# Expert layer of a hybrid encoder step: gate/up of the next slot issued ahead of the inner turns and the down products

**Profiler page.** The page is one execution under the profiler, slowest core; times in us unless marked ns, Lnnn a source line. Parts: engine busy times, 40 slices in busy tenths (PEclk is TensorE's granted clock), DMA queues, the critical chain, the costliest instruction groups (busy, mean ns, idle before and its releaser), DMA issues. The chain is left out here.

```text
span 1976.0 us, 28235 instructions
## 1 busy us (share of the span) xinstructions
PE 1800.4 (91%) x11545; PEld 1174.6 (59%) x11545; DVE 846.3 (43%) x1510; ACT 425.7 (22%) x823; POOL 168.1 (9%) x222
## 2 busy tenths in 40 slices
PE   6999989999998999999869999899999859999990
PEld 4575565664445688677447788668844435555550
DVE  3928301302007333455234555443366454444447
ACT  4221121004114111112121122301112213333332
POOL 2000000000000000111011111000000002222210
PEclk8999999999999999999979999999999969999995
DMA  9176551021012110201000000111340179787227
GB/s 314 35 104 179 214 167 43 0 48 43 0 36 46 32 33 11 44 22 32 11 23 7 9 13 13 53 41 32 126 156 36 39 271 312 271 285 273 86 76 281
DMA packets 143688, 188.69 MB, mean 95 GB/s; under 512 B 20913, under 2 KB 117801, under 8 KB 140377
## 3 DMA queue, kind: packets, MB, share of 16 engines
q1 hardware_dynamic: 129210, 155.70, 25.5%
q0 software_dynamic: 8112, 28.04, 4.3%
q10 hardware_dynamic: 6240, 3.15, 0.6%
HBM read 158.32 MB, written 27.37 MB: 94 GB/s over the span
## 5 line engine op out<-in xcount | busy, mean ns | idle before, releaser
L3393 PE MATMUL ex_ps<-ex_ring,ex_xt 128*64 x800 | 178.9, 382 | 2.3 <-DVE ex_xt L3487 2.3
L3394 PE MATMUL ex_ps<-ex_lane_in,ex_xt 128*64 128x256 f32 x800 | 178.9, 382 | 0.0
L3393 PEld LDWEIGHTS ex_ps<-ex_ring,ex_xt 128*64 128x64 f32 x800 | 110.5, 138 | 68.0 <-issue 17.8
L459 PE MATMUL fr_ps<-h,fr_w_gate 128*128 128x364 f32 (+1 forms) x384 | 121.8, 476 | 2.1 <-DMA fr_w_gate<-in_w_gate 2.1
L3394 PEld LDWEIGHTS ex_ps<-ex_lane_in,ex_xt 128*64 128x64 f32 x800 | 110.5, 138 | 0.0
L459 PEld LDWEIGHTS fr_ps<-h,fr_w_gate 128*128 128x128 f32 x384 | 72.7, 192 | 52.0 <-issue 8.9
L3413 PE MATMUL ex_ps<-ex_ring,ex_inner_t 128*64 x200 | 91.9, 602 | 6.5 <-issue 6.5
L1767 PE MATMUL cv_ps<-h,late 128*128 128x364 f32 (+1 forms) x288 | 91.7, 481 | 3.0 <-PEq L3561 3.0
L3414 PE MATMUL ex_ps<-ex_lane_down,ex_inner_t 128*64 128x512 f32 x200 | 92.0, 603 | 0.0
L1767 PEld LDWEIGHTS cv_ps<-h,late 128*128 128x128 f32 x288 | 56.1, 196 | 37.7 <-issue 6.7
L2345 PE MATMUL gd_ps<-h,out_w 128*128 128x364 f32 (+1 forms) x192 | 70.0, 499 | 2.0 <-DMA out_w<-in_w_in 2.0
(11 more groups left out here) (662 smaller groups left out, 3280.3 us busy)
## 6 DMA issues: line engine op xcount, KB each, us to landing
fr_y_cols<-in_w_ada SPq DMA_DIRECT2D x8, 2048.0 KB, 8.0
ex_ring<-in_w_exp_gate SPq DMA_DIRECT2D x16, 1024.0 KB
ex_ring<-in_w_exp_up SPq DMA_DIRECT2D x16, 1024.0 KB
ex_ring<-in_w_exp_down SPq DMA_DIRECT2D x16, 1024.0 KB
ex_ring<-ys_dram SPq DMA_DIRECT2D x8, 1024.0 KB, 11.8
mix<-in_x_prompt SPq DMA_DIRECT2D x8, 512.0 KB, 10.8
glu_w_br<-in_w_ada SPq DMA_DIRECT2D x4, 1024.0 KB, 13.9
branch<-in_w_in SPq DMA_DIRECT2D x2, 2048.0 KB, 14.8
```

What stands on the lines that cost most here:

```text
L459: last = nc.tensor.matmul(ps[n][:, 0:width], w_gate[:, j % 2, k], g.h[:, k, at:at + width], start=k == 0, stop=k == KD - 1)
L3393: nc.tensor.matmul(bank[A, 0:FF], xt[:, s % 2, k, A], own, start=k == 0, stop=k == KD - 1, skip_group_check=True)
L3394: last = nc.tensor.matmul(bank[B, 0:FF], xt[:, s % 2, k, B], lane_in[:, s % 2, k, f], start=k == 0, stop=k == KD - 1, skip_group_check=True)
```

**Starting point.**

| what | value |
|---|---|
| median of 3 runs | 1978.42 us (1976.21 to 1980.03) |
| span of the profiled execution | 1976.0 us |
| TensorE busy over the span | 1800.4 us (91%) |
| VectorE busy over the span | 846.3 us (43%) |
| routing, from its first VectorE instruction to its last | 1578.25 to 1604.59 us |
| first to last matmul of the experts' gate/up | 1611.5 to 1923.4 us |
| TensorE busy from 1740 to 1840 us | 97.32 of 100 us, granted clock 1.00 |
| TensorE busy from 1611 to 1660 us | 41.61 of 49 us, granted clock 0.92 |

**Computes.**

```python
out = jnp.zeros_like(hf)
for e in range(N_EXPERTS):           # 16
    he = jax.nn.silu(hf @ p['w_exp_gate'][e]) * (hf @ p['w_exp_up'][e])     # 1024 -> 256
    out = out + combine[:, e:e + 1] * (he @ p['w_exp_down'][e])             # 256 -> 1024
```

**Patch.** Gate and up become one product of 512 columns into one bank, with two such banks in turn, and TensorE issues gate/up of slot s + 1 before the inner turns, the eight turns of slot s + 2 and down of slot s. VectorE and ScalarE follow in that order, so VectorE's copy-in for slot s + 2 now comes after the unload of slot s + 2, and the gains and rows out of slot s after that. The loads count on two semaphores, for even and odd experts, and each place that reads the ring's place and one count now reads the place and two counts. The third expert's load is issued in the routing stage, as soon as the second has landed. The table of sub-tile owners is counted in a column (one sub-tile to a partition) and turned to a row by a matmul, and the tables of counts are worked out on one partition. The row gathers are issued up to four slots ahead in program order.

```diff
             load_expert(sp, g, d, 0)
-            sp.wait_ge(g.experts_loaded, 48)
+            sp.wait_ge(g.experts_loaded[0], 48)
             load_expert(sp, g, d, 1)
+            sp.wait_ge(g.experts_loaded[1], 48)
+            load_expert(sp, g, d, 2)
...
+            pe.wait_ge(S["owned"], 1)
+            nc.tensor.matmul(ps[6][0:1, 0:SUBS], owner_col[:], g.ident[:, 0:SUBS], start=True, stop=True).then_inc(S["owners"], 1)
...
+            then(nc.vector.tensor_scalar(passed[:], ends[:], token[:, 0:1], None, ALU.is_le))
+            nc.vector.tensor_reduce(owner_col[:], passed[:], AX.X, ALU.add).then_inc(S["owned"], 1)
...
-            then(nc.vector.tensor_tensor(passed[:], ends[:].unsqueeze(1).broadcast_to([P, SUBS, NE]), count.unsqueeze(2).broadcast_to([P, SUBS, NE]), ALU.is_lt))
-            then(nc.vector.tensor_reduce(owner[:], passed[:], AX.X, ALU.add))
...
+            dve.wait_ge(S["owners"], 1)
+            then(nc.vector.tensor_scalar(owner[:], ps[6][0:1, 0:SUBS], float(NE - 1), None, ALU.min))
...
 
-            then(nc.vector.tensor_scalar(owner[:], owner[:], 48.0, 48.0, ALU.mult, ALU.add))
-            then(nc.vector.tensor_copy(g.need[:], owner[:]))
-            then(nc.vector.tensor_scalar(ends[:], ends[:], 1.0, None, ALU.add))
+            for q in range(2):
+                then(nc.vector.tensor_scalar(last[:, q], owner[:, LANES - 1::LANES], 2.0 - q, None, ALU.add))
+            then(nc.vector.tensor_copy(last_i[:], last[:]))
+            then(nc.vector.tensor_scalar(last_i[:], last_i[:], 1, None, ALU.logical_shift_right))
+            then(nc.vector.tensor_copy(last[:], last_i[:]))
+            then(nc.vector.tensor_scalar(last[:], last[:], 1.0, 48.0, ALU.max, ALU.mult))
+            then(nc.vector.tensor_copy(g.need[:], last[:]))
+
+            then(nc.vector.tensor_scalar(ends[:], ends[:], LANES - 1.0, None, ALU.add))
...
-            for e in range(2, NE):
-                sp.wait_ge(g.experts_loaded, 48 * e)
+            for e in range(3, NE):
+
+                sp.wait_ge(g.experts_loaded[(e - 1) % 2], 48 * ((e + 1) // 2))
...
-            def turn_low(s):
+            def turn(s):
                 pe.wait_ge(x_loaded[s % 2], 16 * (s // 2 + 1))
                 if s:
                     pe.wait_ge(S["xt_out"], 2 * s)
-                for k in range(4):
-                    last = nc.tensor.transpose(low_ps[:, P * k:P * k + P], x[:, s % 2, P * k:P * k + P], g.ident[:])
-                last.then_inc(S["low_turned"], 1)
-
-            def turn_high(s):
-                for k in range(4):
-                    last = nc.tensor.transpose(high_ps[:, P * k:P * k + P], x[:, s % 2, P * (4 + k):P * (5 + k)], g.ident[:])
+                for k in range(KD):
+                    last = nc.tensor.transpose((low_ps, high_ps)[k // 4][:, P * (k % 4):P * (k % 4) + P], x[:, s % 2, P * k:P * k + P], g.ident[:])
+                    if k == 3:
+                        last.then_inc(S["low_turned"], 1)
                 last.then_inc(S["high_turned"], 1)
+
+            def place_of(s):
+                place = bass.ds(pe.value_load(g.ring_of[0:1, 2 * s:2 * s + 1], min_val=0, max_val=RING - 1), 1)
+                even = pe.value_load(g.need[0:1, 0, s:s + 1], min_val=48, max_val=48 * NE)
+                odd = pe.value_load(g.need[0:1, 1, s:s + 1], min_val=48, max_val=48 * NE)
+                pe.wait_ge(g.experts_loaded[0], even)
+                pe.wait_ge(g.experts_loaded[1], odd)
+                return place
 
             def gate_up(s, place):
                 pe.wait_ge(S["xt_out"], 2 * s + 2)
                 pe.wait_ge(S["in_copied_act"], s + 1)
                 pe.wait_ge(S["in_copied_dve"], s + 1)
-                if s:
-                    pe.wait_ge(S["inner"], s)
-                for f, (bank, done) in enumerate(((gate_ps, "gate_psum"), (up_ps, "up_psum"))):
-                    for k in range(KD):
-                        own = g.ring[:, place, FF * (2 * k + f):FF * (2 * k + f) + FF].rearrange("p r f -> p (r f)")
-                        nc.tensor.matmul(bank[A, 0:FF], xt[:, s % 2, k, A], own, start=k == 0, stop=k == KD - 1, skip_group_check=True)
-                        last = nc.tensor.matmul(bank[B, 0:FF], xt[:, s % 2, k, B], lane_in[:, s % 2, k, f], start=k == 0, stop=k == KD - 1,
-                                                skip_group_check=True)
-                    last.then_inc(S[done], 1)
+                if s >= 2:
+                    pe.wait_ge(S["inner"], s - 1)
+                for k in range(KD):
+                    nc.tensor.matmul(gu_ps[s % 2][A], xt[:, s % 2, k, A], ring_part(place, 2 * FF * k, 2 * FF), start=k == 0, stop=k == KD - 1,
+                                     skip_group_check=True)
+                    last = nc.tensor.matmul(gu_ps[s % 2][B], xt[:, s % 2, k, B], lane_in[:, s % 2, k], start=k == 0, stop=k == KD - 1,
+                                            skip_group_check=True)
+                last.then_inc(S["gu_psum"], 1)
 
             def turn_inner(s):
                 pe.wait_ge(S["inner"], s + 1)
+                if s:
+                    pe.wait_ge(S["inner_t"], s)
...
-            turn_low(0)
-            turn_high(0)
+            turn(0)
+            now = place_of(0)
+            gate_up(0, now)
+            turn(1)
             for s in range(SLOTS):
-                place = bass.ds(pe.value_load(g.ring_of[0:1, 2 * s:2 * s + 1], min_val=0, max_val=RING - 1), 1)
-                need = pe.value_load(g.need[0:1, 2 * s:2 * s + 1], min_val=48, max_val=48 * NE)
-                pe.wait_ge(g.experts_loaded, need)
-                gate_up(s, place)
                 if s + 1 < SLOTS:
-                    turn_low(s + 1)
+                    after = place_of(s + 1)
+                    gate_up(s + 1, after)
                 turn_inner(s)
-                if s + 1 < SLOTS:
-                    turn_high(s + 1)
-                down(s, place)
+                if s + 2 < SLOTS:
+                    turn(s + 2)
+                down(s, now)
+                now = after
...
             act.preload_act_table(ACT.Silu)
-            place = place_of(0)
-            copy_in(0, place)
+            now = place_of(0)
+            copy_in(0, now)
             unload(0)
+            copy_down(0, now)
+            after = place_of(1)
+            copy_in(1, after)
             for s in range(SLOTS):
-                copy_down(s, place)
-                if s + 1 < SLOTS:
-                    place = place_of(s + 1)
-                    copy_in(s + 1, place)
-                act.wait_ge(S["gate_psum"], s + 1)
+                act.wait_ge(S["gu_psum"], s + 1)
                 if s:
                     act.wait_ge(S["inner"], s)
-                nc.scalar.activation(silu[:], gate_ps[:, 0:FF], ACT.Silu).then_inc(S["silu"], 1)
+                nc.scalar.activation(silu[:], gu_ps[s % 2][:, 0:FF], ACT.Silu).then_inc(S["silu"], 1)
                 if s + 1 < SLOTS:
                     unload(s + 1)
+                if s:
+                    if s + 1 < SLOTS:
+                        after = place_of(s + 1)
+                        copy_in(s + 1, after)
+                    copy_down(s, now)
+                now = after
...
             def copy_in(s):
                 place = bass.ds(dve.value_load(g.ring_of[0:1, 2 * s + 1:2 * s + 2], min_val=0, max_val=RING - 1), 1)
-                need = dve.value_load(g.need[0:1, 2 * s + 1:2 * s + 2], min_val=48, max_val=48 * NE)
-                dve.wait_ge(g.experts_loaded, need)
+                even = dve.value_load(g.need[0:1, 0, s:s + 1], min_val=48, max_val=48 * NE)
+                odd = dve.value_load(g.need[0:1, 1, s:s + 1], min_val=48, max_val=48 * NE)
+                dve.wait_ge(g.experts_loaded[0], even)
+                dve.wait_ge(g.experts_loaded[1], odd)
                 if s >= 2:
-                    dve.wait_ge(S["up_psum"], s - 1)
-                nc.vector.tensor_copy(lane_in[:, s % 2, ACT_K:].rearrange("p k g f -> p (k g f)"),
-                                      g.ring[:, place, 2 * FF * ACT_K:2 * FF * KD].rearrange("p r x -> p (r x)")).then_inc(S["in_copied_dve"], 1)
+                    dve.wait_ge(S["gu_psum"], s - 1)
+                nc.vector.tensor_copy(lane_in[:, s % 2, ACT_K:].rearrange("p k x -> p (k x)"), ring_part(place, 2 * FF * ACT_K, 2 * FF * (KD - ACT_K))).then_inc(
+                    S["in_copied_dve"], 1)
...
             copy_in(0)
             unload(0)
+            copy_in(1)
             dve.wait_ge(g.gains_loaded, 32)
             nc.vector.tensor_tensor(gain_diff, g.gain[:, 1], g.gain[:, 0], ALU.subtract).then_inc(S["gain_diff"], 1)
             dve.wait_ge(S["gain_diff"], 1)
+            weigh(0)
+            unload(1)
             for s in range(SLOTS):
-                if s:
-                    rows_out(s - 1)
+                turned(s)
                 if s + 1 < SLOTS:
-                    copy_in(s + 1)
-                dve.wait_ge(S["silu"], s + 1)
```

(156 more changed lines are left out.)

**Outcome.** The kernel needs nearly the same time, 0.43% more.

The changed kernel takes 1985.02 us (median of 6 runs, 1982.79 to 1989.19) against 1977.95 us before (6 runs): a ratio of 1.0043, 95% interval 1.0030 to 1.0056. It is slower; 1967 us was forecast. The profiled execution of the changed kernel is the slowest of its six, so the differences of the two traces add up to 11.4 us and not to 7.

A forecast was written before the change was run, and what follows sets the result against it. TensorE was taken to set the slot's pace, with VectorE's copy-in moving onto its path; 3 us from 24 slots plus 7 at the start made 10 us, giving 1967 us, between 1951 and 1978.

The forecast's parts named there:

- the copy-in moves onto the path: VectorE's copy-in for the slot after next, now following the unload and so the turns, was to lie between gate/ups.
- the reads at 2.1 us: On VectorE, three reads ahead of the copy-in: about 2.1 us from the preceding instruction's start, against 1.44 with two.
- the copy at 1.76: VectorE's copy-in itself, forecast at 1.76 us on the path to the next gate/up.
- a gap of 5.4 us: From the end of gate/up to the next: turns, reads, copy and handover summed to 5.4 us, nearly the earlier 5.29.
- 12.2 us and a gain of 3 us from 24 slots: Expert slots: about 12.2 us each instead of 12.30, saving only some 3 us over 24 slots.
- Two smaller terms: Between gate/ups: ten turns with handover estimated at 1.3 us, and a handover of 0.2 us after the copy.
- The rival named in the forecast: Expert slots: reads cost more than forecast, slot 12.7 us, start's gain eaten, 1981 us; slower overall given 0.10.
- The gain of 7 us at the start: First slots: earlier third load and second gate/up right behind the first gain about 9 us, less 2 for later loads.
- later loads take back 2: Start of the experts: later loads, only 3 us or so ahead, take back 2 of the 9 us gained.
- the 1957 that the forecast named for reads that hide: Expert slots: if VectorE's reads hide, the kernel takes about 1957 us; no separate chance given.
- no difference: Routing: losing two wide VectorE operations and getting several small ones in a row was to leave the time unchanged.

**Why the prediction was wrong.**

**The main cause.** Gate/up ahead of the inner turns and down does take TensorE's waits away: with VectorE's three reads moved ahead of its wait for the inner turns, and nothing else, a slot took 11.69 us, the next gate/up followed down without a gap, and the kernel took 1967.2 us against 1977.2 before. As changed, those reads stand between the unload and the copy-in of the slot after next, on the way from the turns to the next gate/up, and hold TensorE: a slot of 12.58 us, 0.28 more than before and 0.89 more than with the reads out of the way. That is 17.8 us of the kernel by the medians, and it turned a gain of 10 us into a loss of 7.

**The mechanism was forecast, its sum was not carried through.** The forecast saw that the copy-in moves onto the path, and put the reads at 2.1 us (measured 2.10) and the copy at 1.76 (1.76). It added the terms up to a gap of 5.4 us from the end of one gate/up to the next. That is more than the 5.29 us of before, so with its own 7.0 us for gate/up it makes a slot of 12.4 us and no gain; yet the forecast went on with 12.2 us and a gain of 3 us from 24 slots. Two smaller terms were short too: 1.34 us from the end of gate/up to the unload, not 1.3, and 0.36 from the end of the copy to the next gate/up, not 0.2. The gap is 5.56 us, and the last 20 slots lost 5.5 us. The rival named in the forecast, a slot of 12.7 us that eats the gain of the start, comes nearest; but the reads did not cost more than forecast, and the start had won too little to set against it.

**The gain of 7 us at the start was the wrong step.** The forecast let the second slots gain 9 us, because the second gate/up stands ahead of the first down and the third load comes sooner, and later loads take back 2. The second slot did gain 9.8 us on the first, but 4.9 of them were gone by the fifth, and the first gate/up came 3.1 us later, counted from the first expert load. Net, from the first load to the fifth gate/up, 1.8 us were won. The fifth expert's load waits for the first slot's down, which now comes later: it was issued 59.0 us after the first load where it had been issued 59.1 us after it, though the fourth load was 9.9 us sooner. With the first slot alone put back into the old order, the fifth gate/up came only 1.8 us later, though the second came 5.0 us later.

**The end had no term.** Work that is run ahead at the start is left over at the end: the turn and down of slot 23 stand behind the last gate/up, 4.69 us, the last down then waits 1.8 us for ScalarE's copy of its weights, and its products ran partly at the lower clock (0.69 granted) and took 1.7 us longer. From the last gate/up to the end the trace has 66.28 us in place of 59.28. No run put the last slots back into the old order; but from the last gate/up to the first product of the last down all five traces of the new order have 13.9 to 14.0 us, and both of the old order 8.82. So by the traces the start won 1.8 us, the end lost 7.0, and the 20 slots between lost 5.5, where a gain of 7, nothing and a gain of 3 had been forecast. The run with the reads out of the way shows it as well: its 20 slots won 12.6 us, but all else from the first load to the end lost 3.7, and it took 1967.2 us, not the 1957 that the forecast named for reads that hide.

**Routing was not without effect.** The third expert's load in the routing stage delayed the first gate/up: without it the first gate/up came 33.82 us after the first load was issued, with it 36.37. Left out, the kernel took 1987.6 us, within the uncertainty of the changed kernel's 1985.0. The delay does not lie in VectorE's operations, which the forecast had rightly called no difference: they end 25.8 to 26.6 us after the first load in every trace. It lies on GpSimd, for which all engines wait at the end of the stage: its last row gather runs beside the third load and lands after 8.3 us, without that load after 5.6, and its drain, which ends about 0.1 us after that landing, takes 9.6 to 10.1 us in the four traces with the load and 6.8 to 7.3 in the three without.

**What fell.** That the loads or TensorE's own reads set the slot of 12.58 us: both were left as they were where the slot fell to 11.69 us. That a read costs wherever it stands: a third read added on each engine of the kernel before left the slots at 12.30 us and the time at 1977.24 against 1977.17 us.

**What to carry to other kernels.**

A read of a table into a register delays what stands behind it on its engine; put it ahead of the engine's wait, where it was free here, and not between the wait and the work that others wait for. When an order is changed to hide one engine's waits, add up the whole row of the engine that then feeds it, to the next start, and compare it with the gap of before. What an order wins by running ahead at the first step can be owed at the last: add up the end too.

**What the runs showed of the hardware.**

A read of one value held up VectorE's next instruction by about 0.64 us where it stood behind an instruction that had waited (2.10 us with three reads, 1.46 with two, from one instruction's start to the next), and not at all where it came ahead of the wait (0.61 us from unload to copy-in, back to back). The reads come one after the other (0.62 us from the second to the third); the first ran beside the unload, which takes 0.69 us. "Advanced Engine Details and Errata" of the Trainium skill, "Sequencer Loop", says that other engine instructions can be read and queued while a control instruction is being worked on; here the copy-in, which uses the values read, started only after all three reads.

The last down products ran partly at the lower clock in the changed kernel (4.75 us from first to last start, 0.69 granted from 1935 to 1940.5 us) and at the full clock with the reads early (3.05 us, 1.00 granted from 1914 to 1918 us), behind the same wait of 2.25 us from the turn's start to down's. What the engine did before the wait differs: it stood 0.67 us in each slot of the changed kernel, and not at all in the other. The other runs go the same way: 4.75 us in the two whose slots also had this wait, 3.05 us in the one that reads a single count and stood 0.02 to 0.03 us in most slots. That this is the reason was not tested.
